# Shift and scale weights in eight row blocks between the flips of x, and the head-column product moved behind the key norms

## The chip, the cores and the metric

The kernel runs on one core of one Trainium2 chip. The time is device microseconds of one launch; three runs of the kernel before gave 771.54, 772.4 and 773.0 us, median 772.4 us. A profiled execution was taken apart from these.

## The reference, cut to what matters

One step of a hybrid decoder layer, for a prompt of 256 tokens and 8 sample tokens that share all weights, all in float32:

```python
mod = jax.nn.silu(c) @ w['w_mod'] + w['b_mod']          # c: 9 conditions, w_mod: 1024 x 6144
sh1, sc1, gt1, sh2, sc2, gt2 = split(mod, 6)
h = rms_norm(x, w['g_norm1']) * (1 + sc1) + sh1
proj = h @ w['w_in']                                     # q | k | v | forget | z | xBC | dt | gates
q = rms_norm(q, g_q); k = rms_norm(k, g_k)               # per head
logf = log_sigmoid(forget + b_f); dt = softplus(dtr + dt_bias)
...                                                      # attention, Mamba branch, merge, w_o
h2 = rms_norm(x, w['g_norm2']) * (1 + sc2) + sh2         # router, top-2 experts of one group
```

The change concerns only the first lines: the shift and scale of the first sub-layer (`sh1`, `sc1`, the first 2048 columns of `w_mod`), the normed `h`, the first products with `w_in`, and the 48 "head columns" of `w_in` (32 for dt, 16 for the forget logits).

## The kernel before, in words

One Python function writes out one instruction stream for each engine. The order is written by hand: a list `jobs` (L246 on) names the pieces of work, and each engine walks that same list and does its own share of each piece. A piece that TensorE computes into PSUM has a bank: seven banks go round in the order of the jobs, so a job's bank comes free when the seventh job before it has been read. Bank 7 (`sbank`) stands apart.

Weights come through a ring of six 1 MB slots (`weight_ring`). SyncE's queue issues the loads in the order in which the jobs first use them (L613 to L644), each behind a wait for the product that used the slot before. The first eight loads wait for nothing: they are the 8 MB of `w_mod` for shift and scale, two of them in other places (`att_T`, and a part of `conv_out` that is free until later). Each is a [128 x 2 x 1024] piece: two blocks of 128 rows, 4 KB runs. ScalarE's queue issues the small loads and x (L890 to L912); both queues share the same DMA engines.

The start runs so. The conditions are turned (`cT`), x is turned by TensorE into `xT` (jobs `xt`, "the flips of x", L1687), and the vectors too (`vecs`). Job `("mod", 1)` multiplies the conditions by the scale half of `w_mod`, `("mod", 0)` by the shift half (L1727); each is 8 row blocks times 4 column tiles of 256 that TensorE does side by side, summed in one bank, copied by ScalarE (L945), turned back (`modt`, L1687) and given its bias by VectorE (L1259). Between the pieces of `("mod", 0)` stand eight products of x with itself whose result nobody reads (L1723). The row norms of x come by `ssq`: ScalarE squares x (L931), a product with a diagonal spreads the reciprocal roots over a bank (L1743), ScalarE copies it (L947).

`h` is then made in steps: VectorE multiplies x by gain and norm block by block (L1207, `normed`), ScalarE adds the shift for the prompt columns (L919, `shifted`).

The job `fd` (L1754) is the product with the 48 head columns. It stands ahead of the key products. Behind it VectorE runs a chain of some thirty small operations on 48 rows (L1294 to L1329: softplus, log-sigmoid, cumulative sums), with ScalarE's exponentials between them (L952 to L964); both engines do this chain in the place of `fd` in their own streams. `ft` later turns the results.

Then come four key products (`k`, L1777), eight query products (`q`, L1770) and the head norms. For each group of four products VectorE squares the copies that ScalarE made (L1345), TensorE sums them (`kn`, `qn`, L1781), ScalarE takes the root (L980) and VectorE its reciprocal (L1347), and TensorE spreads it over the heads (`kb`, `qb`, L1787), where VectorE multiplies (L1351). ScalarE's copies of the products (L976) are done in job order as well.

The rest (values, attention, the Mamba branch, the merge, the experts) is the same list further on.

## Time and profile before

| | us |
|---|---|
| median of three runs | 772.4 |
| profiled execution | 773.71 |
| its span, first to last instruction | 772.1 |
| TensorE busy | 734.2 (95%) |
| VectorE, ScalarE busy | 377.7, 290.2 |
| first key product starts | 39.88 |

The span is the time from the first to the last instruction; 1.6 us of the profiled execution lie outside it. TensorE ("PE") is the engine whose work fills the span; the weight loads into it ("PEld") run beside its products. A row of the trace gives the start, the duration, the engine, the line of the kernel, the operation with its output and inputs, how many instructions were merged into the row, and in brackets how long the engine stood idle before and what ended that wait. One float32 product of the program shows as two MATMUL records.

### The profile page before, as it was taken

To read this page: it belongs to the slowest core of one execution; us is meant where nothing else is said; L and a number is where in the kernel's file an instruction comes from. 1 tells how busy PE (TensorE), PEld (TensorE's weight loads), DVE (VectorE), ACT (ScalarE), POOL (GpSimd) and SP (SyncE) were. 2 spreads that over 40 slices of the span, in tenths; PEclk is the share of its full clock that TensorE was granted. 3 is DMA by queue.
4 is the path that set the end of the run, shared out by engine and by line. 5 is a ranking of instruction groups with operands and counts; after the bars stand their busy time and mean duration, and the time that the engine had idled before them with its cause. 6 is when DMAs were issued, how large, how long until landed. Compare 5 with 4: busy or idle time off the path is not lost.

```text
span 772.1 us, 12374 instructions
## 1 busy us (share of the span) xinstructions
PE 734.2 (95%) x4469; PEld 503.4 (65%) x4469; DVE 377.7 (49%) x959; ACT 290.2 (38%) x678; POOL 97.7 (13%) x169
## 2 busy tenths in 40 slices
PE   3999999999999989999998999999999999999987
PEld 3575687778785767889877888887634344434434
DVE  1363337777674078587999421022422343324324
ACT  3222147665775123667967001002512122212201
POOL 4331012121110112522110100000010000000000
PEclk9999999999999999999999999999999999999999
DMA  9997365979785713329999977568899999999992
GB/s 318 320 346 230 109 206 157 308 251 316 230 308 177 221 17 103 116 92 352 384 287 321 320 288 281 171 230 336 308 413 422 417 421 423 416 421 421 417 414 82
DMA packets 88649, 219.48 MB, mean 284 GB/s; under 512 B 11989, under 2 KB 55597, under 8 KB 75144
## 3 DMA queue, kind: packets, MB, share of 16 engines
q1 hardware_dynamic: 73360, 181.71, 64.3%
q0 software_dynamic: 7840, 31.67, 12.2%
q10 hardware_dynamic: 7384, 5.25, 2.2%
q8 instruction: 38, 0.62, 0.3%
q14 instruction: 27, 0.22, 0.1%
HBM read 207.07 MB, written 13.22 MB: 285 GB/s over the span
## 4 chain that ended last, share of the span: by engine, by line
PE 62%; SPq 11%; DVE 8%; DMA 7%; ACT 6%; issue 4%; ACTq 1%; POOLq 1%; POOL 0%; DVEq 0%
PE bank L1777 17%; SPq L597 8%; PE bank L2018 7%; PE bank L2110 6%; PE bank L1687 4%; PE bank L2026 4%; PE bank L2135 4%; SPq L595 3%; PE bank L1770 3%; PE bank L2000 3%; PE bank L1727 3%; DMA arena<-in_w_up 3%; DMA arena<-in_state_ssm 2%; DVE arena L1466 2%; DMA arena<-in_x_sample 1%
## 5 line engine op out<-in xcount | busy, mean ns | idle before, releaser
L1777 PE MATMUL bank<-h_normed,weight_ring 128*128 128x264 f32 x1024 | 239.0, 390 | 1.7 <-ACT conv_work L1088 1.7
L1777 PEld LDWEIGHTS bank<-h_normed,weight_ring 128*128 128x128 f32 x1024 | 192.6, 191 | 37.2 <-issue 4.2
L2110 PE MATMUL bank<-arena,h_normed 128*64 128x512 f32 x136 | 60.4, 594 | 0.0
L2018 PE MATMUL bank<-y_T,weight_ring 128*128 128x264 f32 x256 | 57.4, 387 | 0.4 <-DVE y_T L1503 0.4
L2018 PEld LDWEIGHTS bank<-y_T,weight_ring 128*128 128x128 f32 x256 | 48.6, 190 | 8.6 <-issue 0.5
L1587 DVE TENSOR_TENSOR arena<-arena,bank 128x512 f32<-128x512 f32 x8 | 8.4, 1052 | 85.1 <-PE bank L2110 85.1
L1687 PE MATMUL bank<-identity,arena 128*128 128x128 f32 (+5 forms) x218 | 31.0, 283 | 13.6 <-ACT arena L904 9.3
L1080 ACT ACTIVATE arena<-conv_out,early_small 128x128 f32<-128x128 f32 x128 | 38.3, 388 | 11.7 <-DVE arena L1466 11.1
L2135 PE MATMUL bank<-arena 128*64 128x512 f32 x88 | 39.2, 595 | 0.0
L1390 DVE SCALAR_TENSOR_TENSOR conv_work<-conv_work,conv_out 128x288 f32<-128x288 f32 x72 | 37.9, 526 | 2.5
L873 POOL DMA_INDIRECT h_normed<-h_scratch,token_rows x7 | 7.1, 1018 | 248.7 <-DVE token_rows L1554 135.1
L1687 PEld LDWEIGHTS bank<-identity,arena 128*128 128x128 f32 (+5 forms) x218 | 26.4, 151 | 17.4 <-issue 11.0
L2110 PE MATMUL bank<-conv_out,h_normed 128*64 128x512 f32 x76 | 34.7, 595 | 2.6 <-DMA arena<-in_w_up 2.5
L1134 ACT ACTIVATE h_normed<-bank,conv_tails 128x128 f32<-128x128 f32 x64 | 17.4, 382 | 51.4 <-PE bank L1687 47.9
L1594 DVE SCALAR_TENSOR_TENSOR x_residual<-bank,conv_out,x_residual 128x256 f32<-128x256 f32 x64 | 30.0, 478 | 9.1 <-PE bank L2158 5.9
L2110 PE MATMUL bank<-weight_ring,h_normed 128*64 128x512 f32 x112 | 31.7, 592 | 0.0
L2000 PE MATMUL bank<-att_T,weight_ring 128*128 128x264 f32 x128 | 28.9, 387 | 2.4 <-ACT arena L1086 2.4
L1770 PE MATMUL bank<-h_normed,weight_ring 128*64 128x264 f32 x256 | 29.8, 389 | 0.0
L2026 PE MATMUL bank<-arena,weight_ring 128*128 128x264 f32 x128 | 29.4, 389 | 0.0
L1512 DVE TENSOR_TENSOR arena<-arena,bank 128x264 f32<-128x264 f32 x8 | 3.4, 429 | 51.9 <-PE bank L2018 51.9
L2000 PEld LDWEIGHTS bank<-att_T,weight_ring 128*128 128x128 f32 x128 | 24.3, 190 | 6.9 <-ACT arena L1086 2.9
L2110 PEld LDWEIGHTS bank<-arena,h_normed 128*64 128x64 f32 x136 | 18.3, 137 | 16.0 <-issue 16.0
(403 smaller groups left out, 1226.2 us busy)
## 6 DMA issues: line engine op xcount, KB each, us to landing
weight_ring<-in_w_in SPq DMA_DIRECT2D x36, 1024.0 KB, 6.2
weight_ring<-in_w_mod SPq DMA_DIRECT2D x22, 1024.0 KB, 9.8
arena<-in_w_down SPq DMA_DIRECT2D x11, 1024.0 KB, 23.5
arena<-in_w_gate SPq DMA_DIRECT2D x10, 1024.0 KB, 13.8
weight_ring<-in_w_down SPq DMA_DIRECT2D x10, 1024.0 KB, 14.7
weight_ring<-in_w_up SPq DMA_DIRECT2D x9, 1024.0 KB, 24.9
arena<-in_state_ssm POOLq DMA_DIRECT2D x8, 1024.0 KB, 11.6
out_ssm_sample<-arena POOLq DMA_DIRECT2D x8, 1024.0 KB, 9.1
```

Of the source, the lines that this page charges most:

```text
L597: sp.dma_start(half[s], src).then_inc(moe_full[s // 2], 16)
L1080: ins = fn(bx[:, NST * c:NST * c + NST], bc[:, b, 0, :], ACT.Copy, scale=xdt[:, c, b:b + 1])
L1390: link(v.scalar_tensor_tensor(acc, x[:, w:w + XO], vec[:, 104 + 24 * w + i:105 + 24 * w + i], acc, ALU.mult, ALU.add), conv_ready if w == ...
L1594: v.scalar_tensor_tensor(xT[:, c, 0:NP], comb_bank(c, last)[:, 0:NP], modT[:, 40 + c, NS:NC], xT[:, c, 0:NP], ALU.mult, ALU.add)
L1687: return tr(out, x, ident[0:k, 0:k])
L1770: ins = mm(ps[64 * x:64 * x + 64, 0:T], slot(s)[:, c, o:o + HD], hT[:, c, :], start=c == 0, stop=c == KD - 1, tile_position=(0, 64 * x))
L1777: ins = mm(ps[:, 0:T], w, hT[:, c, :], start=c == 0, stop=c == KD - 1)
L2000: ins = mm(ps[:, 0:T], w, attT[:, c, :], start=c == 0, stop=c == KD - 1)
L2018: ins = mm(ps[:, 0:T], w, yT[:, c, :], start=c == 0, stop=c == NXB - 1)
L2026: ins = mm(ps[:, 0:T], slot(s)[:, c, 128 * (i % 2):128 * (i % 2) + 128], gT[:, c, :], start=c == 0, stop=c == KD - 1)
L2110: ins = mm(banks[i][BLK * e:BLK * e + BLK, :], xg[:, 4 * h + c, BLK * e:BLK * e + BLK], ws[e][c], start=h == 0 and c == 0, stop=h == 1 and ...
L2135: ins = mm(banks[2 + q][BLK * e:BLK * e + BLK, :], aT[:, 2 * h + c, BLK * e:BLK * e + BLK], ws[e][c][:, 512 * q:512 * q + 512], start=h == ...
```

## The change

- Shift and scale are loaded together, as eight blocks of 128 rows and 2048 columns (8 KB runs), instead of two halves in four pieces of 4 KB runs. Each block is a job `mc` of its own: four column tiles of 512, summed over the eight blocks in bank 7. The `mc` jobs stand between the flips of x, in the order in which the blocks are loaded.
- After the eighth block ScalarE copies the bank in two halves, and two jobs `mt` turn them. Each `mt` gives four of the eight row blocks of `h`.
- VectorE multiplies all of x by the norm at once behind `ssq`, before shift and scale are there. What is left per block is one operation with scale and shift: two blocks by ScalarE and two by VectorE in each `mt`. The first key product takes the blocks in the order 0, 4, 1, 5, 2, 6, 3, 7 and waits for each.
- Three products that nobody reads stand behind the second `mt`; the eight of before are gone.
- `fd` moves from ahead of the key products to behind `kb`, `ft` to behind the first `qb`. The query products keep their order; `qn` 0 comes behind `q` 5 instead of `q` 4. The load of the head columns moves behind the first three slots of `w_in`.
- GpSimd waits for the first key product instead of `("mod", 0)` before it loads cache pages. The rest renames semaphores.

TensorE's queue at the start, of before from the first product with `w_mod` on (bank 5 gathers the scale half, bank 1 the shift half):

```order
L1687 MATMUL bank4<-identity,arena 128x104 [waits vectors_landed,bank_read4]
L1687 MATMUL bank4<-identity,arena 128x96
L1727 MATMUL bank5<-weight_ring,early_small 32x256 [waits slot_full0,bank_read4,bank_read5]
L1727 MATMUL bank5<-weight_ring,early_small 32x256 x7
L1727 MATMUL bank5<-weight_ring,early_small 32x256 [waits slot_full1]
L1727 MATMUL bank5<-weight_ring,early_small 32x256 x7
L1727 MATMUL bank5<-weight_ring,early_small 32x256 [waits slot_full2]
```

And the changed one, from the first block on (bank 7 gathers both halves; `x_landed` is the wait for x):

```order
L1749 MATMUL bank7<-weight_ring,early_small 32x512 [waits slot_full0,bank_read5]
L1749 MATMUL bank7<-weight_ring,early_small 32x512 x3
L1749 MATMUL bank7<-weight_ring,early_small 32x512 [waits slot_full1,bank_read5]
L1749 MATMUL bank7<-weight_ring,early_small 32x512 x3
L1715 MATMUL bank6<-identity,arena 128x128 [waits x_landed]
L1715 MATMUL bank6<-identity,arena 128x128 x3
L1715 MATMUL bank0<-identity,arena 128x128 [waits x_landed]
L1715 MATMUL bank0<-identity,arena 128x128 x3
L1749 MATMUL bank7<-weight_ring,early_small 32x512 [waits slot_full2,bank_read5]
L1749 MATMUL bank7<-weight_ring,early_small 32x512 x3
```

The products with `w_mod` stood behind all flips and now stand between them, one block at a time.

TensorE's queue around the first query norm (`qn` 0), of before: the spreading of the key norms, two query products, then the sums that wait for VectorE's squares.

```order
L1787 MATMUL bank4<-conv_work 128x264 [waits qk_squared,constants_built,bank_read4]
L1770 MATMUL bank5<-h_normed,weight_ring 64x264 [waits slot_full3,bank_read5]
L1770 MATMUL bank5<-h_normed,weight_ring 64x264 x15
L1770 MATMUL bank6<-h_normed,weight_ring 64x264 [waits slot_full4,bank_read6]
L1770 MATMUL bank6<-h_normed,weight_ring 64x264 x15
L1781 MATMUL bank0<-conv_out,early_small 32x264 [waits qk_squared,bank_read0]
L1781 MATMUL bank0<-conv_out,early_small 32x264 x3
```

And of the changed kernel, from right behind the spreading of the key norms: the head-column product (L1793, `early_small`, 48 columns, into bank 1) and four query products (banks 2 to 5):

```order
L1793 MATMUL bank1<-h_normed,early_small 48x264 [waits head_weights_landed,bank_read1]
L1793 MATMUL bank1<-h_normed,early_small 48x264 x7
L1813 MATMUL bank2<-h_normed,weight_ring 64x264 [waits slot_full3,bank_read2]
L1813 MATMUL bank2<-h_normed,weight_ring 64x264 x15
L1813 MATMUL bank3<-h_normed,weight_ring 64x264 [waits slot_full3,bank_read3]
L1813 MATMUL bank3<-h_normed,weight_ring 64x264 x15
L1813 MATMUL bank4<-h_normed,weight_ring 64x264 [waits slot_full4,bank_read4]
L1813 MATMUL bank4<-h_normed,weight_ring 64x264 x15
L1813 MATMUL bank5<-h_normed,weight_ring 64x264 [waits slot_full4,bank_read5]
L1813 MATMUL bank5<-h_normed,weight_ring 64x264 x15
L1824 MATMUL bank6<-conv_out,early_small 32x264 [waits qk_squared,bank_read6]
L1824 MATMUL bank6<-conv_out,early_small 32x264 x3
```

The head-column product went from ahead of the keys to here, and four query products stand between it and the sums of the first query norm.

ScalarE's queue at the same place of the changed kernel (`head_rows` and `expand_in` are the head chain's, `arena` takes the copies of the query products):

```order
L968 DMA cf_scratch<-head_rows 16x256 [waits dt_logf_and_sums_ready,head_exps_ready]
L971 ACTIVATE head_rows<-head_rows 32x128
L971 ACTIVATE head_rows<-head_rows 32x128 [waits act_step]
L973 ACTIVATE head_rows<-head_rows 32x128 [waits act_step]
L974 ACTIVATE expand_in<-expand_in 32x8 [waits act_step]
L986 ACTIVATE arena<-bank2 128x264 [waits bank_filled2,head_exps_ready]
L986 ACTIVATE arena<-bank3 128x264 [waits bank_filled3,bank_read2]
L986 ACTIVATE arena<-bank4 128x264 [waits bank_filled4,bank_read3]
L986 ACTIVATE arena<-bank5 128x264 [waits bank_filled5,bank_read4]
L990 ACT_TABLE_LOAD [waits qk_normed,bank_filled6]
```

The head chain, which stood ahead of the copies of the four key products, now stands ahead of those of query products 2 to 5.

The diff, cut to its core:

```diff
+        condrow = u[:].rearrange("p c t -> p (c t)")[:, 8 * T:8 * T + 512]
-        jobs = [("cT",)] + [("xt", a, f) for a in range(3) for f in range(2)]
...
-        jobs += [("k", i) for i in range(4)] + [("q", 0), ("ft",), ("q", 1), ("kn", 0), ("q", 2)]
+        jobs = [("cT",), ("mc", 0), ("mc", 1), ("xt", 0, 0), ("xt", 0, 1), ("mc", 2), ("xt", 1, 0), ("xt", 1, 1), ("mc", 3)]
+        jobs += [("xt", 2, 0), ("xt", 2, 1), ("mc", 4), ("mc", 5), ("ssq", 0), ("cst", 0), ("cst", 1), ("mc", 6), ("vecs",)]
+        jobs += [("mc", 7), ("mt", 0), ("mt", 1)] + [("k", i) for i in range(4)] + [("q", 0), ("kn", 0), ("q", 1)]
...
-        side_home = {("mod", 2): NSLOT, ("mod", 3): NSLOT + 1}
+        side_home = {("cond", 6): NSLOT, ("cond", 7): NSLOT + 1}
@@ loads
-                if s == ("in", COL_K):
+                if s == ("in", SW):
                     load_small()
...
+                if s[0] == "cond":
+                    sp.dma_start(dst, wmod[:, s[1]:s[1] + 1, 0:2 * D]).then_inc(slot_full[r], 16)
@@ GpSimd
-            bk, use = bank_of[("mod", 0)]
+            bk, use = bank_of[("k", 0)]
             pool.wait_ge(bank_filled[bk], use)
@@ ScalarE
-            def shifted():
...
+                elif k == "mc":
+                    if j[1] == KD - 1:
+                        act.wait_ge(cond_used, KD)
+                        for h in range(2):
+                            fn(condrow[:, 256 * h:256 * h + 256], sbank[:, 256 * h:256 * h + 256], ACT.Copy).then_inc(cond_rows, 1)
+                elif k == "mt":
+                    act.wait_ge(gsc_ready, j[1] + 1)
+                    for c in (2 * j[1], 2 * j[1] + 1):
+                        fn(hT[:, c, 0:NP], hT[:, c, 0:NP], ACT.Identity, scale=gsc[:, c, NS:NC], bias=modT[:, c, NS:NC])\
+                            .then_inc(h_low, 1)
@@ VectorE
+            def modulated(h):
...
+                for x in range(2):
+                    ks = slice(4 * x + 2 * h, 4 * x + 2 * h + 2)
+                    ins = v.scalar_tensor_tensor(gsc[:, ks, :], modT[:, KD + ks.start:KD + ks.stop, :], 1.0,
...
+                link(ins, gsc_ready)
+                hs = both(hT[:, :, NP:T])
+                link(v.tensor_tensor(hs, hs, both(gsc[:, :, 0:NS]), ALU.mult))
+                link(v.tensor_tensor(hs, hs, both(modT[:, 0:KD, 0:NS]), ALU.add))
+                for c in (4 + 2 * h, 5 + 2 * h):
+                    v.tensor_scalar(hT[:, c, 0:NP], hT[:, c, 0:NP], gsc[:, c, NS:NC], modT[:, c, NS:NC], ALU.mult, ALU.add)\
+                     .then_inc(h_high, 1)
...
                 elif k == "ssq":
                     read_out(dve, j)
+                    link(v.tensor_tensor(hT[:], xT[:], rs[:, 0:1, :].to_broadcast([128, KD, T]), ALU.mult))
@@ TensorE
+                elif k == "mc":
+                    c = j[1]
+                    read_out(pe, ("cT",))
+                    landed(("cond", c))
+                    for i in range(4):
+                        ins = mm(sbank[32 * i:32 * i + 32, :], cT[:, c, :], slot(("cond", c))[:, 0, 512 * i:512 * i + 512],
+                                 start=c == 0, stop=c == KD - 1, tile_position=(0, 32 * i))
+                    ins.then_inc(cond_used, 1)
+                    continue
+                elif k == "mt":
+                    pe.wait_ge(cond_rows, j[1] + 1)
...
+                        for _ in range(3):
+                            mm(sbank[:, 0:T], xT[:, 0, 0:128], xT[:, 1, :], start=True, stop=True)
...
-                    for c in range(KD):
+                    for c in (0, 4, 1, 5, 2, 6, 3, 7):
+                        if j == ("k", 0):
+                            pe.wait_ge(h_high, c % 4 + 1)
+                            if c < 4:
+                                pe.wait_ge(h_low, c + 1)
```

## Rows read from the trace of the kernel before

**Rows 1.** Chain of waits in order of time: start us, duration us, what.
```profile
3.10 10.30 DMA arena<-in_x_sample
18.59 5.56 PE bank L1727 x64
...
36.22 3.73 PE bank L1754 x16
39.95 14.44 PE bank L1777 x64
...
136.73 3.59 PE bank L1727 x64
```

**Rows 2.** The page's second part: busy tenths of TensorE in 40 slices.
```profile
PE   3999999999999989999998999999999999999987
```

**Rows 3.** DMA queues, 9 to 11 us: packets, MB, share (q10 ScalarE's, q1 SyncE's).
```profile
q10 hardware_dynamic: 111, 0.44, 53.6%
q1 hardware_dynamic: 109, 0.39, 48.4%
```

**Rows 4.** DMA packets and mean rate, 22 to 24 us, then 600 to 602 us.
```profile
DMA packets 284, 0.82 MB, mean 408 GB/s; under 512 B 85, under 2 KB 85, under 8 KB 284
...
DMA packets 116, 0.86 MB, mean 430 GB/s; under 512 B 11, under 2 KB 11, under 8 KB 11
```

**Rows 5.** SyncE's timeline, and the DMA issue with its us to landing: last weight piece.
```profile
7.25 3.45 SPq L638 DMA_DIRECT2D conv_out<-in_w_mod  x1
...
conv_out<-in_w_mod SPq DMA_DIRECT2D x1, 1024.0 KB, 24.1
```

**Rows 6.** Timeline of ScalarE and VectorE, 14 to 36 us: start us, us, engine, line.
```profile
20.06 0.61 DVE L1280 TENSOR_SCALAR conv_out<-identity,small 128x128 f32<-128x128 f32 x3
33.75 0.39 ACT L945 ACTIVATE early_small<-bank 128x256 f32<-128x256 f32 x1 [8.16 <-PE bank L1727]
34.28 0.41 PE L1687 MATMUL bank<-identity,early_small 128*128 128x128 f32 x2 [0.66 <-ACT early_small L945]
34.80 0.42 DVE L1259 TENSOR_TENSOR conv_out<-bank,conv_out 128x36 f32<-128x36 f32 x2 [4.74 <-PE bank L1687]
35.52 1.33 DVE L1288 COPY conv_states<-bank 128x96 f32<-128x96 f32 x6
```

**Rows 7.** Groups by line and form, VectorE, 95 to 160 us: busy, mean ns.
```profile
L1376 DVE TENSOR_SCALAR arena<-arena,small 128x256 f32<-128x256 f32 x6 | 2.1, 354 | 0.2
```

**Rows 8.** TensorE's timeline, query products, norms and the first scores.
```profile
67.08 1.05 PE L1787 MATMUL bank<-conv_work 32*128 32x264 f32 x8 [0.23 <-DVE conv_work L1347]
68.06 7.34 PE L1770 MATMUL bank<-h_normed,weight_ring 128*64 128x264 f32 x64
75.33 0.68 PE L1781 MATMUL bank<-conv_out,early_small 128*32 128x264 f32 x8
...
106.31 0.93 PE L1809 MATMUL bank<-arena 64*128 64x128 f32 x8
```

**Rows 9.** Timelines of VectorE, ScalarE, GpSimd: square, copies behind the chain, first score bias.
```profile
59.89 1.26 DVE L1345 TENSOR_TENSOR conv_out<-arena 128x1056 f32<-128x1056 f32 x1
...
56.59 2.08 ACT L976 ACTIVATE arena<-bank 128x264 f32<-128x264 f32 x5 [0.21 <-ACT expand_in L964]
...
66.77 0.95 POOL L779 TENSOR_SCALAR_AFFINE_SELECT arena<-arena 128x256 f32<-128x256 f32 x2 [5.30 <-DMA arena<-cf_scratch]
```

**Rows 10.** Windows of TensorE: stretch, length, busy (records), granted clock, DMA share, GB/s.
```profile
282.00:284.00 2.00, 2.00 (x5) 0.50 0.00 0
...
420.00:422.00 2.00, 0.11 (x1) 1.00 1.00 292
```

**Rows 11.** TensorE's timeline, 281 to 293 us.
```profile
281.24 0.66 PE L1928 MATMUL bank<-arena 128*64 128x128 f32 x8 [1.86 <-issue]
281.83 5.52 PE L1777 MATMUL bank<-h_normed,weight_ring 128*128 128x264 f32 x16
...
289.00 3.83 PE L1777 MATMUL bank<-h_normed,weight_ring 128*128 128x264 f32 x16
```

More of the change, by code:

```diff
@@ L316, in slots_of @@
             k = j[0]
+            if k == "mc":
+                return [("cond", j[1])]
             if k == "mod":
@@ L629, in _ @@
                     sp.dma_start(wr[:], t["w_router"].rearrange("(k p) e -> p k e", p=128)).then_inc(router_in, 16)
-                if before[s]:
+                if before[s] and before[s][0] == "cond":
+                    sp.wait_ge(cond_used, before[s][1] + 1)
+                elif before[s]:
                     b, use = bank_of[last_user[before[s]]]
@@ L1265, in _ @@
                             link(ins)
-                    if j[1] == 1:
-                        normed()
-                    elif j[1] == 0:
-                        hs = hT[:, :, NP:T]
-                        link(v.tensor_tensor(hs, hs, modT[:, 0:KD, 0:NS], ALU.add), h_samples)
+                elif k == "mt":
+                    ps = filled(dve, j)
+                    for r in range(2):
+                        q = 2 * j[1] + r
+                        ins = v.tensor_tensor(modT[:, q:2 * KD:4, :],
+                                              ps[:, 128 * r:128 * r + 128].rearrange("p (i c) -> p i c", i=4)[:, :, 0:NC],
+                                              vec[:, q:2 * KD:4].unsqueeze(2).to_broadcast([128, 4, NC]), ALU.add)
+                        if r:
+                            release(dve, ins, j)
+                        else:
+                            link(ins)
+                    modulated(j[1])
                 elif k == "xt":
@@ L1715, in _ @@
                     ins = flip(ps[:, 104:200], vrow[0:96, 1, :])
+                elif k == "mc":
[7 more added lines that the diff above has]
+                    continue
+                elif k == "mt":
+                    pe.wait_ge(cond_rows, j[1] + 1)
+                    for q in range(2):
+                        ins = flip(ps[:, 128 * q:128 * q + 128], condrow[:, 256 * j[1] + 128 * q:256 * j[1] + 128 * q + 128])
+                    if j[1]:
+                        done(ins, j)
+                        for _ in range(3):
+                            mm(sbank[:, 0:T], xT[:, 0, 0:128], xT[:, 1, :], start=True, stop=True)
+                        continue
                 elif k == "mod":
[L1717 removed]
                     for c in range(KD):
                         s = ("mod", 4 * j[1] + c // 2)
[L1720 to L1723 removed]
                         if c % 2 == 0:
@@ L1765, in _ @@
                         landed(x)
-                    for c in range(KD):
+                    for c in (0, 4, 1, 5, 2, 6, 3, 7):
[3 more added lines that the diff above has]
+                                pe.wait_ge(h_low, c + 1)
                         if k == "q":
```

59 lines of the change are left out of this document (23 added, 36 removed).

## Prediction

> **What bounds the kernel now.** I read the page's second part first, then the chain of waits, then the timeline of each engine over the first 100 us. The second part [rows 2] shows TensorE busy in nearly every slice, 9 tenths or more but for the ends, so what moves TensorE's work moves the end. The chain in order of time [rows 1] shows how the start is made up: x lands at 13.40, then TensorE is busy without a gap worth naming, part of it with products nobody reads, until ScalarE and VectorE make `h`; the head-column product ends at 39.95 and the keys start. From there to the first scores at 106.31 I saw the products follow each other with one wait, of 0.23 us at the key norms [rows 8]. So the question is when the first key product starts, what TensorE must still do behind it, and whether it waits anywhere that it did not before. Work behind that point is released by TensorE's own products and by engines that follow them, so I let a shift there go through to the end one for one; no row shows a slack that takes it up.
>
> **Part 1: the last weight block lands.** Before, the last piece of `w_mod` is issued at 7.25 and lands 24.1 us later, at 31.35 [rows 5]. The bytes stay 8.39 MB; the runs go from 4 to 8 KB. 4 KB runs moved at 408 GB/s in a stretch with little else, the 8 KB runs of the expert weights at 430 GB/s [rows 4]: 20.6 us against 19.5, so 1.1 us sooner, 30.25. The end of the other side would be a block that lands without the head columns' small packets behind it: the nearest row has no such case, so I let it be 1.6 us more, and 0.9 us less if nothing is won by longer runs. Taken: 30.2, bounds 28.7 and 31.4.
>
> **Part 2: from the last block to the first key product.** One block is four tiles of 512 columns. All 64 records of a whole `mod` job took 3.59 us at full clock [rows 1], eight blocks of half the columns, so a block takes 0.9 us: done at 31.1. Then, by the same steps in the trace [rows 6]: copy 0.39, flips 0.41, bias 0.42 for two operations, gains and samples four more of about 0.22, one block of `h` 0.35 [rows 7], and about 0.1 us at each of five handovers: 3.0 us, so `h`'s first blocks at 34.1. TensorE's second pair of flips and the three idle products end at the same time: 31.1 + 0.1 + two copies 0.78 + 0.1 + 0.41 + 6 records of about 0.26 = 34.1. I put the first key product at 34.3. It is paced by `h` for two blocks more, 0.1 us. Against 39.88, where the table has it before, this is **-5.5 us**. The cover: the row norms must be there first. x lands later (below), its norm's diagonals end 7.3 us after x landed (13.40 to 20.67 [rows 1, 6]), then comes the product, a copy, one VectorE multiplication of 2112 columns, twice the 1.26 us of 1056 [rows 9], and the 1.33 us of conv state copies [rows 6].
>
> x shares the DMA engines with the blocks, packet for packet: 111 of ScalarE's queue and 109 of SyncE's in 2 us [rows 3]. With 8 KB packets between its 4 KB ones, x's 17 packets per engine (264 rows of x and 9 of the conditions over 16) wait 17 times another 4 KB, 0.16 us each at the rate of rows 4: 2.7 us, so x lands at 16.1, the diagonals are done at 23.4, and multiplication and copies by about 29 if TensorE is on time. That lies 3 us ahead of the need, and costs nothing. The Trainium skill says the same of the queues ("DMA: Bandwidth & Descriptors", Queues, rings and completion order): an engine goes round its queues and switches at packet boundaries. By that rule the longer runs take bandwidth from x, and rows 3 agree; the sum is the same with it.
>
> **Part 3: the head-column product behind the key norms.** It took 3.73 us, paced by ScalarE [rows 1]; alone its 16 records need about 3.6. It no longer stands ahead of the keys but still stands on TensorE: **+3.7 us**. The wait of 0.23 us at the key norms goes, since VectorE and ScalarE are free there now and ScalarE still has the root's table: **-0.25 us**.
>
> What is late next is the first query norm. Call the end of the head-column product F. Before, F was 39.95, and ScalarE's first copy behind the head chain started at 56.59 [rows 1, 9], F + 16.65. The chain is the same instructions, and VectorE has only its four multiplications for the key norms ahead of it, which start with the product before, so I take the same time. In the changed order ScalarE's copies of `q` 2 and `q` 3 stand behind the chain, 0.42 us each, five in 2.08 [rows 9]; then VectorE squares, 1.26; with the handover TensorE can start the sums at F + 18.85. Between F and the sums TensorE has four query products: two took 7.27 us (68.06 to 75.33 [rows 8]), so four take 14.55. TensorE stands for 18.85 - 14.55 = **+4.3 us**. Queued behind the waiting instruction are all later products; nothing else can be put in. Bounds: 3.6, if VectorE's square begins right behind the second copy and the copies overlap better, and 5.0, if the key norms' last multiplications run into the chain.
>
> **Part 4: TensorE's clock behind that stall.** At 279.38 to 281.24 TensorE stood for 1.86 us; behind it the granted clock is 0.50, the lower of its two levels (1.2 of 2.4 GHz), and a key-like product of 16 records took 5.52 us where the next took 3.83 [rows 10, 11]: 1.7 us lost. At 420 to 422 it was nearly idle, busy 0.11 of 2 us, and the clock stayed at 1.00 [rows 10]. So a wait of 2 us falls on either side; 4.3 us is more than twice the one that lost the clock. Bounds: 0 and 2.6 (half as much again). Taken: **+1.7 us**. With the slow clock the root's table load and the reciprocal are hidden behind `q` 6; with the full clock they stick out by about 0.25. The Trainium skill ("TensorE: Matmul & The Clock Gate", Part 1) has it that the default state is throttled and that activity releases it; by that rule a long stand costs more than its own length, which is what rows 10 and 11 show.
>
> **The rest.** Keys at 34.4 need their weights: the slot is issued as soon as the first block is used and follows the last block in the queue, 2.6 us behind it by the first rate of rows 4 and more with its 1 KB runs, so about 33; from 34.3 on each us that it is later makes the keys as late. The later load of the head columns, the GpSimd wait and `ft` have room: the first score bias was masked by 67.72 [rows 9] and the first scores come at 106.31, while the head chain, from F = 61.5 (34.4 + 14.4 for the keys, two query products, the norms, 3.7), ends 21.5 us later than before.
>
> **Sum.** -5.5 + 3.7 - 0.25 + 4.3 + 1.7 = +3.95 us on the profiled execution's 773.71, so 777.7. That execution lies 1.3 us above the median of the runs shown, so the predicted time is 772.4 + 3.9 = **776.3 us**, slower by half a per cent. A difference under 0.2%, 1.5 us, is about what a measurement of this kernel cannot tell from none.
>
> **Rivals.**
>
> *The clock holds.* The stall is there but TensorE keeps full speed behind it: -5.5 + 3.7 - 0.25 + 4.3 + 0.25 = +2.5, 774.9. For it speaks the stretch at 420, against it the one at 281.
>
> *x or a cold TensorE decides the start.* TensorE's first `mod` took 5.56 us where the same work later took 3.59 [rows 1]: it starts slowly and sped up only inside that dense stretch. Now the products stand apart, with waits for DMA between. If it is still or again at the low level when the last block lands, the block takes 0.9 us more, the flips 0.8, the idle products 1.5, and the first keys lose 1.7: 4.9 on top, less some 1.4 that lie beside VectorE's chain, so 3.5: 779.8. Against it: from 16 us on the flips and the backlog of blocks keep it dense.
>
> *The start wins enough to pay for the rest* (the other side). The place is the landing of the last block. What stands against the early start is 3.7 - 0.25 + 4.3 + 1.7 = 9.45 us, so at a first key product at 30.4 nothing is won or lost, and by 28.9 it is faster by 0.2%; without the lost clock these are 31.9 and 30.4. That needs the last block by about 26.2. For it: the 8 KB runs' 430 GB/s held from the first us, x beside them, would end the bytes near 26.5, and the landing before was held up behind its last packet. Against: before, with rates of 408, the landing came at 31.35. At a first key product at 29.6 and the clock kept, the sum is -10.3 + 3.7 - 0.25 + 4.3 + 0.25 = -2.3, 770.1.
>
> *It does not do what it says*: the blocks come in order and x's flips between; if x came only with the last blocks, the flips would follow the blocks, which is the second rival.
>
> **How the numbers follow.** Forecast 0.55; clock holds 0.15; cold or late start 0.12; start pays 0.18. The forecast's own range is 774.6 to 778.2, from the bounds of landing, stall and clock (the extremes of all together are wider). Faster by over 0.2%: 0.10, from the last rival, whose other 0.08 end within; of the clock that holds, 0.07 end within. So within 0.2%: 0.15; slower 0.75. The range, 772.6 to 779.6, leaves out the faster half of the last rival and the tail of the cold start.
>
> **What would show it.** In the profile of the changed kernel: the first key product at 34.3 (28.9 or earlier: the last rival; 37 or later: the cold one); x's flips starting near 16.1; a wait of TensorE of 4.3 us at the first query norm's sums, ended by VectorE's square, some 18.9 us after the head-column product; a granted clock of 0.50 in the stretch behind it and query products that take 5 us or more there; no wait at the key norms. No stall at the first query norm would make the prediction wrong, as would a later stage that takes up the shift.

## The result, and the profile after

The changed kernel is slower. Four runs gave 777.17, 777.88, 783.56 and 963.14 us; the slowest, at a mean clock of 0.85, was disturbed and is left out of the comparison. Against 772.58 us for the kernel before, the ratio is 1.0084, with a 95% interval from 1.0052 to 1.0116: 6.5 us on 772.6 (4.0 to 9.0), where 3.9 were forecast. The profiled execution took 777.17 us, 3.46 more than the 773.71 of the one before, where the sum said 3.95. So the profiled execution came out close to the sum, and the others lie above it; most of the experiments are about that difference.

TensorE's busy tenths in 40 slices (page, second part), which answer [rows 2]:

```profile
PE   4798899999998989999998999999999999999987
```

The second slice is emptier than before, and the dips in the fourth and fifth (58 to 97 us) are new. The last block of `w_mod` for [rows 5]: its issue on SyncE's timeline, then its us to landing (the last number of the DMA issue):

```profile
5.00 0.49 SPq L643 DMA_DIRECT2D conv_out<-in_w_mod  x1
```

```profile
conv_out<-in_w_mod SPq DMA_DIRECT2D x1, 1024.0 KB, 24.6
```

The chain of waits in order of time, for [rows 1]:

```profile
5.00 24.64 DMA conv_out<-in_w_mod
...
33.88 14.48 PE bank L1820 x64
...
80.22 5.40 PE bank L1813 x32
```

The start of the chain is now the last weight block, landed at 29.64, no longer x. TensorE's timeline, answering [rows 6, 8]:

```profile
15.53 1.97 PE L1715 MATMUL bank<-identity,arena 128*128 128x128 f32 x8 [1.31 <-DMA arena<-in_x_sample]
...
29.77 1.06 PE L1749 MATMUL bank<-conv_out,early_small 128*32 128x512 f32 x8 [1.47 <-DMA conv_out<-in_w_mod]
...
33.88 14.48 PE L1820 MATMUL bank<-h_normed,weight_ring 128*128 128x264 f32 x64 [0.38 <-ACT h_normed L956]
...
56.33 0.73 PE L1830 MATMUL bank<-conv_work 32*128 32x264 f32 x8
56.98 3.54 PE L1793 MATMUL bank<-h_normed,early_small 128*48 128x264 f32 x15
...
79.54 0.68 PE L1824 MATMUL bank<-conv_out,early_small 128*32 128x264 f32 x8 [4.55 <-DVE conv_out L1373]
80.15 5.47 PE L1813 MATMUL bank<-h_normed,weight_ring 128*64 128x264 f32 x32
...
109.36 0.93 PE L1852 MATMUL bank<-arena 64*128 64x128 f32 x8
```

The keys start 6.0 us earlier, the spreading of the key norms has no wait, TensorE stands 4.55 us at the first query norm, the query product behind it takes 5.47 where the others take 3.78, and the first scores come 3.05 us later. What the sums wait for, on ScalarE and VectorE ([rows 9] before):

```profile
76.95 0.21 ACT L974 ACTIVATE expand_in<-expand_in 32x8 f32<-32x8 f32 x1
77.19 1.66 ACT L986 ACTIVATE arena<-bank 128x264 f32<-128x264 f32 x4
...
78.13 1.26 DVE L1373 TENSOR_TENSOR conv_out<-arena 128x1056 f32<-128x1056 f32 x1 [1.33 <-ACT arena L986]
```

ScalarE's four copies stand behind the last operation of the head chain, as the order of its queue says; the first of these products was done some 13 us before (60.42 + 3.65 = 64.1). VectorE waited 1.33 us for two of these copies; up to 76.80 it was busy with the chain itself. Windows of TensorE (stretch, length, busy, granted clock, DMA share, GB/s), for [rows 10]:

```profile
78.00:80.00 2.00, 0.46 (x8) 1.00 0.82 288
80.00:82.00 2.00, 2.00 (x14) 0.58 0.43 86
82.00:84.00 2.00, 2.00 (x14) 0.56 0.45 111
```

### The profile page after: what moved, and what is told of

It reads as the page before. It is cut to its first block, busy times and chain, and to the rows that moved or that the text cites. A ratio compares the mean times of both kernels' runs of the same rounds, so it can differ in the third digit from the quotient of the medians.

```text
span 775.5 us, 12229 instructions
## 1 busy us (share of the span) xinstructions
PE 732.3 (94%) x4395; PEld 499.3 (64%) x4395; DVE 378.5 (49%) x960; ACT 289.1 (37%) x674; POOL 97.9 (13%) x169
## 4 chain that ended last, share of the span: by engine, by line
PE 69%; DVE 11%; ACT 7%; DMA 7%; issue 4%; ACTq 1%; SPq 1%; POOLq 1%; POOL 0%; DVEq 0%
PE bank L1820 17%; PE bank L2153 13%; PE bank L2061 7%; PE bank L2178 6%; PE bank L2069 4%; PE bank L1715 4%; PE bank L2043 3%; DMA conv_out<-in_w_mod 3%; DMA arena<-in_w_up 3%; PE bank L1813 2%; PE bank L2205 2%; DVE arena L1494 2%; PE bank L1768 2%; DVE arena L1498 2%; PE bank L1971 1%
## 5 line engine op out<-in xcount | busy, mean ns | idle before, releaser
L1715 PE MATMUL bank<-identity,arena 128*128 128x128 f32 (+4 forms) x218 | 30.0, 276 | 11.7 <-ACT arena L912 9.3
L1715 PEld LDWEIGHTS bank<-identity,arena 128*128 128x128 f32 (+4 forms) x218 | 25.1, 144 | 19.9 <-issue 13.8
L1622 DVE SCALAR_TENSOR_TENSOR x_residual<-bank,conv_out,x_residual 128x256 f32<-128x256 f32 x64 | 29.9, 475 | 9.1 <-PE bank L2201 5.9
L1813 PE MATMUL bank<-h_normed,weight_ring 128*64 128x264 f32 x256 | 31.7, 404 | 0.0
L2043 PE MATMUL bank<-att_T,weight_ring 128*128 128x264 f32 x128 | 28.9, 387 | 1.6 <-ACT arena L1096 1.6
L2153 PEld LDWEIGHTS bank<-arena,h_normed 128*64 128x64 f32 x136 | 18.3, 137 | 16.0 <-issue 16.0
## 6 DMA issues: line engine op xcount, KB each, us to landing
arena<-in_w_down SPq DMA_DIRECT2D x11, 1024.0 KB, 23.7
weight_ring<-in_w_up SPq DMA_DIRECT2D x9, 1024.0 KB, 24.8
```

The lines of the kernel that those rows point to most:

```text
L1622: v.scalar_tensor_tensor(xT[:, c, 0:NP], comb_bank(c, last)[:, 0:NP], modT[:, 40 + c, NS:NC], xT[:, c, 0:NP], ALU.mult, ALU.add)
L1715: return tr(out, x, ident[0:k, 0:k])
L1813: ins = mm(ps[64 * x:64 * x + 64, 0:T], slot(s)[:, c, o:o + HD], hT[:, c, :], start=c == 0, stop=c == KD - 1, tile_position=(0, 64 * x))
L2043: ins = mm(ps[:, 0:T], w, attT[:, c, :], start=c == 0, stop=c == KD - 1)
L2153: ins = mm(banks[i][BLK * e:BLK * e + BLK, :], xg[:, 4 * h + c, BLK * e:BLK * e + BLK], ws[e][c], start=h == 0 and c == 0, stop=h == 1 and ...
```

## The experiments

Times are medians of 6 to 12 executions beside the kernel before on the same chip (772.85 to 773.03 us). First key and first scores are the starts of the first key product and of the first attention product in the one profiled execution. The clock is the mean of the granted clocks of a kernel's executions; before it is 0.9954 to 0.9962. In the diffs `kb` and `qb0` stand for the four spreadings of the key norms and of the first query norm.

| run | first key | first scores | span of the profile | median | ratio, interval | clock |
|---|---|---|---|---|---|---|
| before | 39.88 | 106.31 | 772.1 | 773.03 | | 0.9962 |
| after_again | 33.61 | 109.97 | 779.2 | 781.57 | 1.0093 [1.0061, 1.0125] | 0.9888 |
| blocks_only | 37.86 | 104.29 | 770.3 | 773.96 | 1.0017 [0.9991, 1.0043] | 0.9926 |
| fd_only | 34.83 | 111.01 | 778.0 | 779.38 | 1.0083 [1.006, 1.0106] | 0.9900 |
| qn_two_later | 33.55 | 103.26 | 770.4 | 773.7 | 1.0005 [0.999, 1.002] | 0.9938 |
| qn_one_later | 35.01 | 105.69 | 771.0 | 778.97 | 1.0058 [1.0021, 1.0095] | 0.9888 |
| stall_filled | 34.05 | 108.36 | 778.7 | 778.13 | 1.0064 [1.0041, 1.0087] | 0.9914 |
| waits_filled | 33.78 | 103.41 | 771.2 | 772.5 | 0.9989 [0.9968, 1.0011] | 0.9962 |
| before_filled | 38.32 | 104.75 | 769.7 | 772.4 | 0.9994 [0.9976, 1.0012] | 0.9968 |
| later_and_filled | 33.95 | 103.58 | 771.8 | 772.27 | 0.9997 [0.9974, 1.002] | 0.9950 |
| start_filled | 33.86 | 110.03 | 775.4 | 779.59 | 1.0077 [1.0048, 1.0107] | 0.9908 |
| no_idle | 34.99 | 112.09 | 780.7 | 782.15 | 1.0108 [1.0065, 1.0151] | 0.9892 |
| runs_4k | 36.69 | 113.27 | 779.8 | 782.97 | 1.0117 [1.0078, 1.0156] | 0.9857 |

### The changed kernel once more

No edit.

> The changed kernel, not altered, timed once more beside the kernel before. The first theory: what the trace shows at the first scores (109.36 us against 106.31, 3.05 us later) is all there is, and the profiled times differ by 3.4 us, so about 776 to 777.5 beside 772.5, ratio 1.0045 to 1.006. The rival: executions without a profile lose more than the profiled one, since the wait at the first query norm or a later one costs more clock in some of them: 779 or more, ratio 1.008 or above, with times scattered over several us.

Six executions from 776.97 us (clock 0.994) to 784.05 us (0.984): the rival. The profiled one took 780.88; up to the first scores it does what the first profile did (3.66 us later than before, stall 4.55), and then it loses 3.5 us more. Its windows of TensorE show the clock at half at two places where it stayed up in the profile of the result:

```profile
410.00:412.00 2.00, 0.62 (x3) 1.00 0.97 377
412.00:414.00 2.00, 2.00 (x7) 0.59 1.02 348
414.00:416.00 2.00, 2.00 (x6) 0.56 1.00 260
...
456.00:458.00 2.00, 2.00 (x7) 0.68 1.09 371
458.00:460.00 2.00, 2.00 (x6) 0.50 1.16 371
```

The first lies behind a wait of 3.13 us (2.03 in the other profile). The second has no wait over 0.41 us ahead of it, only 3.0 us (452.48 to 455.49) of products with 16 to 32 columns for the router.

### One part at a time

blocks_only puts the head-column product back:

```diff
+ ("mt", 1), ("fd",)] + [("k", i) for i in range(4)] + [("q", 0), ("ft",), ("q", 1), ("kn", 0), ("q", 2)] + kb + [("q", 3), ("q", 4), ("qn", 0), ...
- ("mt", 1)] + [("k", i) for i in range(4)] + [("q", 0), ("kn", 0), ("q", 1)] + kb + [("fd",)] + [("q", i) for i in range(2, 6)] + [("qn", 0), ...
```

> The row blocks of w_mod alone: the head-column product is back ahead of the keys, the norms where they were before. The theory: the head-column product starts where the keys start in the changed kernel, 33.9, and the keys 3.6 us later at 37.5, against 39.88 before, so 2.3 us are gained; no wait above 0.3 us up to the scores, which start at 104.0; the time is 2.3 us below before, about 770.2. The rival, that a later stage takes up what the start gains: first scores at 104 all the same, but a time within 0.7 us of before, 772.5.

fd_only moves it in the kernel before, and its load with it:

```diff
- ("cst", 1), ("fd",)] + [("k", i) for i in range(4)] + [("q", 0), ("ft",), ("q", 1), ("kn", 0), ...
+ ("cst", 1)] + [("k", i) for i in range(4)] + [("q", 0), ("kn", 0), ("q", 1)] + kb + [("fd",)] + ...
- if s == ("in", COL_K): load_small()
+ if s == ("in", SW): load_small()
```

> The kernel before with one part of the change alone: the head-column product behind the key norms (and the query norm, the turned results and the load of the head columns where the change puts them); w_mod in halves as before. The theory: keys start at about 36.2, where the head-column product started; TensorE stands about 4.5 us at the first query norm and its clock falls behind it (1.7 us); at the first scores -3.6 + 3.5 - 0.6 + 4.5 + 1.7 = +5.5 us, 111.8; the time is 778. The rival, that the wait has to do with the early start of the changed kernel (weights or copies that come too late for it) and not with the order: no wait above 1 us, a time within 1 us of before.

TensorE's timeline of blocks_only, then of fd_only:

```profile
34.20 3.73 PE L1796 MATMUL bank<-h_normed,early_small 128*48 128x264 f32 x16 [0.37 <-ACT h_normed L956]
37.86 14.51 PE L1819 MATMUL bank<-h_normed,weight_ring 128*128 128x264 f32 x64
...
104.29 0.93 PE L1851 MATMUL bank<-arena 64*128 64x128 f32 x8
```

```profile
34.83 14.48 PE L1782 MATMUL bank<-h_normed,weight_ring 128*128 128x264 f32 x64 [1.03 <-ACT h_normed L920]
...
80.48 1.11 PE L1786 MATMUL bank<-conv_out,early_small 128*32 128x264 f32 x8 [4.55 <-DVE conv_out L1348]
81.52 5.75 PE L1775 MATMUL bank<-h_normed,weight_ring 128*64 128x264 f32 x32
...
111.01 0.93 PE L1814 MATMUL bank<-arena 64*128 64x128 f32 x8
```

At the first scores the blocks give -2.0 us and the move +4.7, together +2.7 against the +3.05 of the whole. That this comes out so close is luck, for the one profile of the kernel before began slowly: its first job with `w_mod` took 5.63 us on the timeline (5.56 in the chain of [rows 1]). In fd_only, which has the same jobs up to there, it took 3.66, and the keys came 1.4 us sooner than the expected 36.2. It took 3.66 us as well in before_filled (a run further down), which leaves all work ahead of 240 us as it was before. TensorE's timeline of before_filled:

```profile
17.99 3.66 PE L1730 MATMUL bank<-weight_ring,early_small 128*32 128x256 f32 x64
...
34.66 3.73 PE L1757 MATMUL bank<-h_normed,early_small 128*48 128x264 f32 x16 [1.03 <-ACT h_normed L919]
...
104.75 0.93 PE L1812 MATMUL bank<-arena 64*128 64x128 f32 x8
```

So the old start reaches the first scores at 106.31 in one execution and at 104.75 in another. Beside the second, the blocks give only -0.5 us, the move +6.3, and the whole change +4.6 (5.2 in after_again); the parts add up within about 1 us. How often the other executions of the kernel before begin slowly is not recorded, and the clock column does not count it: the rows of that slow stretch show a granted clock of 1.00.

The stall is 4.55 us with the old start too, so it belongs to the order alone. In the times fd_only shows its loss in full (ratio 1.0083), but a gain of 2.0 us does not show for blocks_only (1.0017, executions from 770.29 to 779.82); its own profile has the clock at 0.50 behind a wait of 2.80 us for the sixth block, at 24 us.

### The first query norm later

```diff
- kb + [("fd",)] + [("q", i) for i in range(2, 6)] + [("qn", 0), ("q", 6)] + qb0 + [("ft",), ("q", 7), ("v", 0), ("qn", 1), ("v", 1)] + ...
+ kb + [("fd",)] + [("q", i) for i in range(2, 8)] + [("qn", 0), ("v", 0)] + qb0 + [("v", 1), ("qn", 1), ("ft",), ("v", 2)] + ...
```

> The changed kernel with the first query norm two query products later: head-column product, query products 2 to 7, then the first query norm, a value product, the spreading, a value product, the second query norm, the head chain's flips. The theory: the squares are ready about 19 us behind the head-column product, six query products take 21.8, so TensorE does not wait at the first query norm and its clock holds; the shift at the first scores is -6.0 + 3.55 - 0.55 = -3.0 us, 103.3, and the time 769.5, below both kernels. The rival, that the wait only moves: the second query norm or the first scores now come too early for VectorE and ScalarE and TensorE stands there for 2 us or more; the time is 771.5 or above.

```diff
+ kb + [("fd",)] + [("q", i) for i in range(2, 7)] + [("qn", 0), ("q", 7)] + qb0 + [("ft",), ("v", 0), ("v", 1), ("qn", 1), ("v", 2)] + ...
```

> The changed kernel with the first query norm one query product later, behind query product 6. The theory: five query products cover 18.2 of the 19.0 us that the squares need behind the head-column product, so TensorE stands 0.9 us, and since waits of 1.2 to 1.3 us later in the program do not lower the clock, it holds: first scores at 104.2 (103.26 with two products, 109.36 with none). The rival: any wait at this place lowers the clock: query product 7 takes over 5 us, first scores at 106 or later.

TensorE's timeline of qn_two_later, then of qn_one_later:

```profile
60.09 21.69 PE L1813 MATMUL bank<-h_normed,weight_ring 128*64 128x264 f32 x191
81.71 0.68 PE L1824 MATMUL bank<-conv_out,early_small 128*32 128x264 f32 x8
...
103.26 0.93 PE L1852 MATMUL bank<-arena 64*128 64x128 f32 x8
```

```profile
80.66 0.68 PE L1824 MATMUL bank<-conv_out,early_small 128*32 128x264 f32 x8 [1.00 <-DVE conv_out L1373]
81.28 3.78 PE L1813 MATMUL bank<-h_normed,weight_ring 128*64 128x264 f32 x32
```

With two more products the stall is gone and the first scores come at 103.26, as worked out. With one, TensorE stands 1.00 us and the product behind takes 3.78: a wait of this length kept the clock in this execution. Its scores come 1.5 us later than expected since the clock fell at 24 us and the keys started at 35.01. Its other executions, 771.58 to 783.5 us, mostly lost far more (median 778.97, clock 0.9888); where, its one profile does not tell. And qn_two_later, 3.05 us ahead of before at the first scores (1.5 ahead of before_filled), times like the kernel before: the 769.5 of its expectation missed. Its clock is 0.9938 against 0.9962, 1.9 us of 773. One fall in its profile, at the router's products again, and one place where before fell and it did not, behind a wait of 1.93 us (1.86 before, [rows 11]):

```profile
280.00:282.00 2.00, 2.00 (x13) 1.00 0.00 0
...
446.00:448.00 2.00, 1.60 (x21) 0.61 1.08 377
448.00:450.00 2.00, 2.00 (x6) 0.53 1.10 352
```

### The stall occupied

```diff
+ if j == ("qn", 0):
+     for _ in range(9): mm(sbank[:, 0:T], xT[:, 0, 0:128], xT[:, 1, :], start=True, stop=True)
  pe.wait_ge(qk_sq, ...)
```

> The changed kernel with nine products of x with itself, read by nobody, ahead of the sums of the first query norm, about 4.0 of the 4.55 us for which TensorE stood. The first theory: the stall itself stays (it is VectorE's and ScalarE's), but the granted clock holds at 1.00 behind it, query product 6 takes 3.78 us instead of 5.47 to 5.92, the first scores come at 107.7 to 108 and the time falls by about 2 us against the changed kernel. The rival: query product 6 is slow for another reason (its weights, or copies that come late), then it stays above 5 us and the time does not move.

```profile
75.08 4.27 PE L1824 MATMUL bank<-x_residual 128*128 128x264 f32 x18
79.62 0.68 PE L1827 MATMUL bank<-conv_out,early_small 128*32 128x264 f32 x8 [0.26 <-DVE conv_out L1373]
80.23 3.78 PE L1813 MATMUL bank<-h_normed,weight_ring 128*64 128x264 f32 x32
```

The sums start where they did, and the product behind is at full speed: the slow one was the clock's doing, 1.7 us of loss that the stall brings on top of its length. The first scores come only 1.0 us sooner than in the profile of the result (108.36): the keys came 0.2 us later, and the spreading of the query norm now waits 0.22 us for VectorE and takes 1.05 us instead of 0.73. In the times the expected gain of 2 us is not shown: 1.0064 [1.0041, 1.0087] overlaps with the 1.0093 [1.0061, 1.0125] of the changed kernel. The Trainium skill ("TensorE: Matmul & The Clock Gate", Part 1) says that activity releases the throttle; products that compute nothing count as such here.

### Later waits occupied

```diff
+ fills = {("so", 0): 2, ("ab", 0, 0): 2, ("y", 0, 0): 3, ("g", 13): 3, ("pa", 1): 3}
+ for _ in range(fills.get(j, 0)): mm(sbank[:, 0:T], xT[:, 0, 0:128], xT[:, 1, :], start=True, stop=True)
```

> The kernel with the first query norm two products later, and with products that nobody reads ahead of five later waits of TensorE: two each (0.9 us) at 243 and 273 us, three each (1.4 us) at 279, 402 and 418 us. The theory: what is left between this kernel's first scores, 3.05 us earlier than before, and its median, 0.7 us above before, is the clock that falls at one or the other of these later waits and differs from execution to execution; with the waits filled the mean clock of the executions is 0.996 or more and the time 770.5, 2.5 us below before. The rival: the early start is taken up by work of VectorE, ScalarE or DMA further on, whatever the clock; then the time stays at 773 to 774.

The same edit in the kernel before:

> The kernel before with the same products that nobody reads ahead of the same five later waits, as the control of the run above. The theory: the fall of the clock at 282 us, which it has in nearly all executions, goes, 1.5 us, so about 771.5 and a clock of 0.998. The rival: idle products at these places only cost time, 773 or more.

The clock rises, to 0.9962 from 0.9938 and to 0.9968 from 0.9954, but the median of waits_filled is 772.5, 1.2 us less where 3.2 were expected, and before_filled is no different from before (0.9994; 0.998 was expected of its clock): its profile has no fall at 282 us, but one at 446. So the clock is a part at most, and the rival has a place in the profile. Chain of waits of the profiled execution:

```profile
399.59 1.14 DVE arena L1498
400.73 13.99 DMA arena<-in_state_ssm
415.55 1.30 DVE arena L1494
...
422.04 8.06 PE bank L2046 x35
```

From 355 to 420 us VectorE's work on the states is the limit, and here it waited for a state's load; the product at 422.04 starts only 0.5 us before that of the kernel before (422.56), where the same load stands in the chain (13.79 us), although TensorE was 2.9 us ahead at the scores. In qn_two_later the load is not in the chain and the product comes at 418.60; in before_filled the load is there (13.13 us) and the product comes at 418.84. So this load can take up an early start in one execution, and does not in every one.

### The start

```diff
+ if c in (5, 7):                                  # c: block of w_mod
+     read_out(pe, ("xt", 2, 1))
+     for _ in range(3 if c == 5 else 1): mm(ps_idle, xT[:, 0, 0:128], xT[:, 1, :], start=True, stop=True)
```

In the changed kernel this is start_filled; with qn_two_later and three products ahead of ("y", 0, 0) it is later_and_filled.

> The changed kernel with the same four products in the waits for the sixth and the eighth block and nothing else. The theory: in three of seven profiled executions of kernels with the row blocks the clock fell at 22 to 30 us, and the first key product came 0.2 to 1.5 us later than in the others; with the waits filled it does not fall there and the first key product comes at 33.6 to 34.1; the stall of 4.5 us and the clock behind it stay, first scores at 109.4 to 110, time 779 to 781. The rival: the start's clock is what makes the changed kernel's executions scatter from 777 to 784; then they come together at 777 to 778.

> The kernel with the first query norm two products later, and products that nobody reads at three places of waits: three ahead of the sixth block of w_mod, one ahead of the eighth, three ahead of the wait at 279 us; the waits at 402 and 418 us, where VectorE's chain is the limit, are left alone. The theory: two of the places where the clock falls in some executions go, at 24 us and at 279 us; first key product at 33.6 to 34.1, first scores at 103.3 to 103.8, mean clock 0.997, time 771, 1.5 to 2 us below before. The rival: VectorE's chain between 355 and 420 us takes up the early start whatever TensorE does: 772.5 or more, no difference from before.

Without the three products behind the second `mt`:

```diff
- for _ in range(3): mm(sbank[:, 0:T], xT[:, 0, 0:128], xT[:, 1, :], start=True, stop=True)
```

> The changed kernel without its three products that nobody reads behind the second half of shift and scale. The theory: TensorE then stands from 32.0 to 33.9, as long as the 1.9 us behind which the clock fell at 282 us, so the keys start at 33.9 but the first of them runs at the low clock, first scores up to 1.7 us later than 109.4. The rival: the flips just before are enough, the clock holds and nothing changes: first scores at 109.4 to 110.

Two transfers of half the columns for each block:

```diff
- sp.dma_start(dst, wmod[:, s[1]:s[1] + 1, 0:2 * D]).then_inc(slot_full[r], 16)
+ for h in range(2):
+     sp.dma_start(dst[:, :, D * h:D * h + D], wmod[:, s[1]:s[1] + 1, D * h:D * h + D]).then_inc(slot_full[r], 16)
```

> The changed kernel with each block of w_mod loaded by two transfers of 4 KB runs instead of one of 8 KB runs. The theory of the prediction: the rate goes from 430 back to 408 GB/s, the last block lands 1.1 us later, 30.7 instead of 29.6, and the first key product comes at 34.9; x lands earlier, near 13.5 to 14.5 instead of 15.3. The rival: the length of the runs does not set the rate; the last block lands at 29.6 as with 8 KB, and what the change won over the 31.35 of before is the load of the head columns that went out of the way.

TensorE's timeline of no_idle, then SyncE's and then TensorE's of runs_4k:

```profile
34.99 16.16 PE L1818 MATMUL bank<-h_normed,weight_ring 128*128 128x264 f32 x64 [1.72 <-ACT h_normed L956]
```

```profile
10.34 3.24 SPq L644 DMA_DIRECT2D conv_out<-in_w_mod  x2
```

```profile
14.38 1.97 PE L1717 MATMUL bank<-identity,arena 128*128 128x128 f32 x8
...
24.61 1.94 PE L1751 MATMUL bank<-weight_ring,early_small 128*32 128x512 f32 x8 [1.52 <-DMA weight_ring<-in_w_mod]
...
36.69 14.48 PE L1822 MATMUL bank<-h_normed,weight_ring 128*128 128x264 f32 x64 [0.38 <-ACT h_normed L958]
```

Without the three idle products TensorE stood 1.72 us ahead of the keys in this profile, and the four key products took 16.16 us instead of 14.48; the clock had already fallen from 24 to 32 us here. The times do not tell it from the changed kernel (1.0108 against 1.0093, with intervals that overlap). Filling the start kept the clock in the two profiled executions and put the first key at 33.86 and 33.95, but the changed kernel still scatters from 776.55 to 783.23 us, so the rival is out, and later_and_filled, at 103.58 with the scores, times as before: the theory's 771 missed. In its profile the clock fell at 404 and 450 us instead. In runs_4k x did come sooner, its flips at 14.38 against 15.53 (15.22 to 16.41 in all profiles with 8 KB runs). The clock fell from 23 to 33 us, so its first key product tells nothing of the landing, but the loads do. This is what the trace has of the two halves of the last block:

```profile
L644 SPq DMA_DIRECT2D conv_out<-in_w_mod x2: 1198/1599/2000, 10.3 to 12.4; - x2
DMA to landing us min/median/max: 17.7/18.0/18.3
```

The first half took 18.3 us, the second, issued at 12.4, 17.7: the block was there at 30.1, between the 30.7 of the theory and the 29.6 of the rival, although it was issued so much later than at 5.00. Nor did the head columns' load make the landing early: in blocks_only it stands where it was and the last block lands at 29.9 (5.11 + 24.8), in fd_only it is moved and the last piece lands at 31.1 (7.43 + 23.7).

## Why the prediction was right or wrong

- **Part 1, the landing.** 29.64 against 30.2: between the bounds, 0.6 us better than taken (its "0.9 us less" should read 1.1, as its bound of 31.4 has it). That the length of the runs did it is shown in small part at most: with 4 KB runs the blocks were there at 30.1, with 8 KB runs at 29.3 to 29.9, and the old pieces at 30.9 to 31.4 in three profiles. What else made it earlier is open. x's flips at 15.53 against 16.1; that the 8 KB runs hold x back is borne out by runs_4k (14.38).
- **Part 2, the first key.** 33.88 against 34.3, so -6.0 instead of -5.5, by the steps named. But the 39.88 that it is measured from is the slow start of one execution; from the 38.32 of before_filled the change gains 4.4 us.
- **Part 3, the head-column product.** It and the four query products behind it took 18.0 us (56.98 to 74.99), 3.5 more than the 14.55 of four alone, against +3.7. No wait at the key norms, and the spreading there took 0.73 instead of 1.05 us as well: 0.3 us that the sum had not. The stall was 4.55 to 4.57 us in every profile with this order (bounds 3.6 and 5.0, taken 4.3). Its cause is the chain behind the head-column product: two query products more ahead of the norm removed it. Of the 4.55 us, 1.33 are VectorE's wait for the copies that stand behind the chain on ScalarE; the rest is the chain on VectorE itself, up to 76.80, and the square behind it. No run took the copies out of the chain's way.
- **Part 4, the clock behind the stall.** 5.47 - 3.78 = 1.7 us as taken, 2.0 and 2.1 in other profiles; shown to be the clock by stall_filled. "The clock holds" is out.
- **The sum.** -6.0 + 3.5 - 0.25 - 0.3 + 4.55 + 1.7 = +3.2, and the scores came at +3.05, the profiled time at +3.46 against +3.95. That it is so close rests in part on the slow start of the profile that it is measured from.
- **The step that failed** is "I let a shift there go through to the end one for one", with the clock lost at one place alone. In the profile of the result the shift did go through (3.05 us at the scores, 2.97 at the last expert's wait, 748.95 against 745.98), but over the executions it did not. The forecast of 776.3 fell short of 772.6 x 1.0084 = 779.1 by 2.8 us, and the repeat's ratio says 1.0093. What stood in its place: the mean clock of 0.9888 against 0.9962 is 0.0074 x 773 = 5.7 us of full clock; the fall at the stall accounts for 1.7 (windows of the result: 0.84 + 0.88) to 3.4 of them (after_again, the time it still stands included), and 2.3 to 4.0 us are, by this estimate, falls at other places that differ from execution to execution. The profiles of the changed kernel and its variants show such falls at 22 to 34, 404 to 414, 446 to 460, and once each at 252 and 552 us.
- **A second step, mis-sized.** "Against 39.88" takes the start of one slow execution for that of all, up to 1.6 us (39.88 against 38.32), and the runs do not say how much of it is in the median.
- **The shift the other way.** Gains did not go through either: 3.05 us at the scores, or 1.5 beside before_filled, are no difference in time for qn_two_later (1.0005). More falls of the clock are shown for it (0.9938), a wait of VectorE's chain for waits_filled; how they share the loss is not settled.
- **The rivals.** The cold start was given 0.12. It is there in some executions: of nine profiles with the row blocks and nothing in their waits the clock fell at 22 to 34 us in five (blocks_only, stall_filled, qn_one_later, no_idle, runs_4k), and the first product with `h` came at 34.05 to 36.69, in the four others at 33.55 to 33.88. In four of the five TensorE had made the first flips at full speed (1.09 us for eight records, 1.97 in the others) and then stood 2.1 to 2.8 us for the sixth block, where the four others stood 0.7 to 1.3. With the fall kept out (start_filled, 1.0077) the times are not told from the changed kernel's. The rival that pays from the start failed: it asked for a first key by 28.9.

What stays open: why the clock falls more often in the later stages of the changed kernel than in that before. One wait there was longer, 2.03 and 3.13 us before the products at 409 to 411 us in its two profiles against 1.73 in the kernel before. But waits of 1.86 to 1.95 us at one place, 279 to 291 us, lowered the clock in some executions and not in others; what sets the one or the other was not tried.

## What to carry to other kernels

A product whose result feeds a long chain on ScalarE and VectorE must be followed by enough independent products for the whole of that chain *and* the copies queued behind it in their own order: here 19 us, of which the order gave 14.5, and two more products would have hidden all of it. A wait of TensorE of a few microseconds is to be priced at its length plus the slow stretch behind it, 4.55 + 1.7 here. And a kernel whose clock drops at chance places is not judged by one profile or three runs: the profiled execution showed 3.5 us of the loss, the executions 6.5 to 8.5. The same holds for the profile of the kernel before, from which every gain is counted: its first key product came at 39.88, that of another execution with the same start at 38.32.

## What the runs showed of the hardware

The granted clock fell to half behind a stretch without any wait over 0.41 us, at the router's products of 16 to 32 columns (446 to 460 us; six profiles of fourteen: after_again, fd_only, qn_two_later, stall_filled, before_filled, later_and_filled), and held in the same stretch of the others, before and after among them. Behind one wait at 279 to 291 us it fell in six profiles (1.86 us in before and fd_only, 1.93 in after_again, 1.95 in after, blocks_only and start_filled) and held in five (1.93 in qn_two_later, 1.95 in qn_one_later, stall_filled, no_idle and runs_4k). Behind the wait ahead of the products at 402 to 414 us it fell in the three profiles where this took 3.13 to 3.24 us (after_again, later_and_filled, no_idle) and held in the ten where it took 1.73 to 2.62. The executions follow the clock roughly: the changed kernel took 776.97 us at a mean clock of 0.994 and 784.05 at 0.984, 7.1 us for 0.010 x 773 = 7.7 us of full clock, but also 782.25 at 0.991. And TensorE can be slow at the start while the granted clock of its rows is 1.00: the kernel before's first job with `w_mod` took 5.63 us in its profile, 3.66 in before_filled.
